# Expert weights of a two-layer trunk: tokens parked in DRAM, and two more resident places for the first expert's gate and up

## What was changed

`extra` gets two more places. One is `x` itself: in both layers SyncE copies `x` to DRAM (`x_parked`) once it is final, waits until that has landed, and loads pair 0 of the experts (half of the first expert's gate and up) into its memory; after the last weights of the layer are issued, `x` is read back, and VectorE waits for that (`x_back`) before the experts' sum is added. The other place is a joint tile `early` of `cs`, the first layer's `sm`, `sc` and `gsc`: in the second layer alone, pair 1 is loaded there, with the first five of the other places. The ring's stream loses these pairs: one in the first layer, two in the second. Expert 0 then releases one slot in the first layer and none in the second. `C_REV` moves ahead of the dead constants. Hunks that only write `sm[l][...]` for `sm[:, l, ...]` are left out.

```diff
@@ -50,16 +50,17 @@
 SB = [(i * 128, min(128, SLOTS - i * 128)) for i in range((SLOTS + 127) // 128)]
 
 
-C_ID, C_ONE, C_LOW, C_SUM, C_ROW = (i * 128 for i in range(5))
+C_ID, C_ONE, C_LOW, C_REV = (i * 128 for i in range(4))
 C_ROT = C_ONE
-C_HEAD = 640
+C_SUM = C_REV + T
+C_ROW = C_SUM + 128
+C_HEAD = C_ROW + 128
 C_COS = C_HEAD + 4
 C_SIN = C_COS + T
 C_CB1 = C_SIN + T
 C_CB0 = C_CB1 + 128
 C_SM = C_CB1 + 256
-C_REV = C_SM + T
-C_END = C_REV + T
+C_END = C_SM + T
 
 
 S_WR = 0
...
@@ -139,14 +140,15 @@
     dense = [(l, pair) for pair in range(P_QI, P_EXP)]
     if l + 1 < DEPTH:
         dense += [(l + 1, P_MOD0 + k) for k in range(KD)]
-    return dense + [(l, P_EXP + j) for j in range(3 * N_EXP) if j not in APART]
-
-
-EXTRA = 8
+    return dense + [(l, P_EXP + j) for j in range(3 * N_EXP) if j not in APART[l]]
+
+
 ROUND = RING // 3
 LATE = 1 + 4 * ROUND
 TAIL = LATE + 3
-APART = range(3 * LATE, 3 * LATE + EXTRA)
+IN_WORK, IN_X, IN_CONSTS = 8, 8, 9
+EXTRA = 10
+APART = [{**{3 * LATE + i: i for i in range(IN_WORK)}, 0: IN_X, **({1: IN_CONSTS} if l == DEPTH - 1 else {})} for l in range(DEPTH)]
 STREAM = [entry for l in range(DEPTH) for entry in stream(l)]
 AT = {entry: i for i, entry in enumerate(STREAM)}
 
...
@@ -238,10 +240,11 @@
         x = sb("x", [128, KD, T])
         h = sb("h", [128, KD, T])
         mod = sb("mod", [128, NMOD, NCOND])
-        gsc = sb("gsc", [128, 2, KD, NCOND])
-        sc = sb("sc", [128, KD, 32])
-        sm = sb("sm", [128, DEPTH, S_END])
-        cs = sb("cs", [128, C_END])
+        early = sb("early", [128, C_END + S_END + KD * 32 + 2 * KD * NCOND])
+        cs = early[:, 0:C_END]
+        sm = [early[:, C_END:C_END + S_END], sb("sm_last", [128, S_END])[:, :]]
+        sc = early[:, C_END + S_END:C_END + S_END + KD * 32].rearrange("p (k n) -> p k n", n=32)
+        gsc = early[:, C_END + S_END + KD * 32:].rearrange("p (w k n) -> p w k n", w=2, n=NCOND)
         gf = sb("gf", [128, KD])
         rms = sb("rms", [128, T])
         wi = sb("wi", [128, 3, 4])
...
@@ -309,11 +312,13 @@
         gu = mraw[:, :]
         zs_rows = carve(2304, 256)
         extra = [carve(4864 + i * PAIR, PAIR) for i in (3, 4, 5, 6, 7, 2, 1, 0)]
+        extra += [x[:, :, :].rearrange("p k t -> p (k t)")[:, 0:PAIR], early[:, C_SUM:C_SUM + PAIR]]
         hflat = h[:, :, :].rearrange("p k t -> p (k t)")
         sel = hflat[:, 0:3 * SLOTS].rearrange("p (n s) -> p n s", s=SLOTS)
         drow = [hflat[:, (6 + i) * T:(7 + i) * T] for i in range(2)] + [pads[:, i * T:(i + 1) * T] for i in range(2)]
-        rows4 = [sm[0:4, l, S_WR:S_WR + T] for l in range(DEPTH)]
+        rows4 = [sm[l][0:4, S_WR:S_WR + T] for l in range(DEPTH)]
         rows_dram = nc.dram_tensor("rows_of_tokens", [DEPTH, 4, T], F32, kind="Internal").ap()
+        x_parked = nc.dram_tensor("tokens_parked", [DEPTH, 128, KD, T], F32, kind="Internal").ap()
         hit = [hflat[:, i * T:(i + 1) * T] for i in range(2)]
         comb = hflat[:, 2 * T:3 * T]
         xs = hflat[:, 3 * T:3 * T + KD * BLK].rearrange("p (k s) -> p k s", s=BLK)
...
@@ -330,6 +335,7 @@
         part_sum, part_kept, part_turned = sem("part_sum"), sem("part_kept"), sem("part_turned")
         part_biased = sem("part_biased")
         extra_w = [sem(f"extra_w{i}") for i in range(EXTRA)]
+        x_out, x_back = sem("x_out"), sem("x_back")
         cond_in = sem("cond_in")
         start_in = sem("start_in")
         consts_in = sem("consts_in")
...
@@ -449,7 +455,7 @@
         def _(sp):
             sp.dma_start(sc[:, :, :], c_in).then_inc(cond_in, 16)
             sp.dma_start(x[:, :, :], x_in).then_inc(start_in, 16)
-            sp.dma_start(cs[:, 0:C_SUM], consts[:, 0:C_SUM]).then_inc(start_in, 16)
+            sp.dma_start(cs[:, 0:C_REV], consts[:, 0:C_REV]).then_inc(start_in, 16)
 
             def load_pages(of, w0, n, s):
                 for b in range(NB):
...
@@ -460,7 +466,14 @@
                                      src.rearrange("o p (n k) -> p (o n) k", n=n)).then_inc(s, 16)
 
             def load_extra(of, j):
-                sp.dma_start(extra[j], wstream[of * PAIRS + P_EXP + APART[j]]).then_inc(extra_w[j], 16)
+                for pair, at in APART[of].items():
+                    if at == j:
+                        sp.dma_start(extra[j], wstream[of * PAIRS + P_EXP + pair]).then_inc(extra_w[j], 16)
+
+            def take_back(of):
+
+                sp.wait_ge(x_out, (of + 1) * 16)
+                sp.dma_start(x[:, :, :], x_parked[of]).then_inc(x_back, 16)
 
             def load_part(p):
 
...
@@ -475,7 +488,8 @@
 
             load_part(0)
             parts_at = {AT[0, P_KAB]: 1, AT[0, P_V]: 2}
-            first_expert = {AT[l, P_EXP]: l for l in range(DEPTH)}
+            first_expert = {AT[l, P_EXP + min(set(range(3)) - set(APART[l]))]: l for l in range(DEPTH)}
+            after_experts = {AT[l, P_EXP + 3 * N_EXP - 1] + 1: l for l in range(DEPTH)}
             first_projection = {AT[l, P_PROJ]: l for l in range(DEPTH)}
             first_out = {AT[l, P_OUT]: l for l in range(DEPTH)}
             pages1_at = {AT[0, P_QB]: 0, AT[1, P_QI] + 4: 1}
...
@@ -485,20 +499,26 @@
                     of = first_projection[i - RING]
                     banks.wait_drained(sp, of, f"z{len(UNITS) - 1}")
                     sp.wait_ge(rows_out, (of + 1) * (16 * 5))
-                    for j in range(5):
+                    for j in (0, 1, 2, 3, 4, IN_CONSTS):
                         load_extra(of, j)
                 if i - RING in first_out:
                     load_extra(first_out[i - RING], 5)
                 if i - RING in first_expert:
                     of = first_expert[i - RING]
+                    xmix.wait(sp, of)
+                    sp.dma_start(x_parked[of], x[:, :, :]).then_inc(x_out, 16)
                     banks.wait_full(sp, of, "hs")
                     load_extra(of, 6)
+                    sp.wait_ge(x_out, (of + 1) * 16)
+                    load_extra(of, IN_X)
                     banks.wait_full(sp, of, f"x{KD - 1}.1")
                     load_extra(of, 7)
+                if i in after_experts:
+                    take_back(after_experts[i])
                 if i in parts_at:
                     load_part(parts_at[i])
                 if i == AT[0, P_V]:
-                    sp.dma_start(cs[:, C_SUM:C_END], consts[:, C_SUM:C_END]).then_inc(consts_in, 16)
+                    sp.dma_start(cs[:, C_REV:C_END], consts[:, C_REV:C_END]).then_inc(consts_in, 16)
                 if i in pages1_at:
                     if pages1_at[i] == 0:
                         sp.wait_ge(extra_in, 16 * 2)
...
@@ -510,6 +530,7 @@
                 if i >= RING:
                     sp.wait_ge(w_free, i - RING + 1)
                 sp.dma_start(ring[:, i % RING, :], wstream[l * PAIRS + pair]).then_inc(w_in[i % RING], 16)
+            take_back(DEPTH - 1)
 
 
         @block.gpsimd
...
@@ -1143,7 +1164,18 @@
                 gather(1, 0)
                 gather(1, FAR)
 
-                ws = [weights(P_EXP + i) for i in range(2)]
+                def expert_weight(e, i, rounds=0):
+
+                    j = 3 * e + i
+                    if j in APART[l]:
+                        at = APART[l][j]
+                        pe.wait_ge(extra_w[at], 16 * (1 if at == IN_CONSTS else l + 1))
+                        return extra[at]
+                    at = AT[l, P_EXP + j]
+                    pe.wait_ge(w_in[at % RING], rounds * 16 + 16 * (at // RING + 1))
+                    return ring[:, at % RING, :]
+
+                ws = [expert_weight(0, i) for i in range(2)]
                 for k in range(KD):
                     if k == 0:
                         banks.wait_drained(pe, l, f"x{KD - 1}.0")
...
@@ -1164,16 +1196,6 @@
                         last = mm(z[:, :], bc(zero[:, 0:1], [1, 128]), bc(zero[:, 0:1], [1, 512]), start=True, stop=False, skip_group_check=True)
                     last.then_inc(cleared, 1)
                     pe.wait_ge(cleared, l + 1)
-
-                def expert_weight(e, i, rounds=0):
-
-                    j = 3 * e + i
-                    if j in APART:
-                        pe.wait_ge(extra_w[APART.index(j)], 16 * (l + 1))
-                        return extra[APART.index(j)]
-                    at = AT[l, P_EXP + j]
-                    pe.wait_ge(w_in[at % RING], rounds * 16 + 16 * (at // RING + 1))
-                    return ring[:, at % RING, :]
 
                 def combine(n, last_one=False):
 
...
@@ -1243,8 +1265,10 @@
                             n = up(0)
                             down(n, 0)
                             turn_and_combine(n)
-                    pe.wait_ge(gu_done, pe.snap(seen, min_val=0, max_val=200) + 1)
-                    pe.sem_inc(w_free, 2)
+                    held = [j for j in range(2) if j not in APART[l]]
+                    if held:
+                        pe.wait_ge(gu_done, pe.snap(seen, min_val=0, max_val=200) + 1)
```

(20 more changed lines are left out.)

## The computation

```python
def trunk_layer(x, c, pos, past, ...):
    ...
    x = x + gt1 * mix
    h = rms_norm(x, g_ffn_l) * (1.0 + sc2) + sh2
    x = x + gt2 * hier_moe(h, w_rg_l, b_rg_l, w_re_l, b_re_l, w_eg_l, w_eu_l, w_ed_l)
    return x, new_rows

    def expert_block(args):
        xb, e = args
        hdn = jax.nn.silu(xb @ w_eg[e]) * (xb @ w_eu[e])
        return hdn @ w_ed[e]
```

## Baseline

| what | value |
|---|---|
| time, median of 3 runs | 1,041.22 us (1,040.82 to 1,042.69) |
| the profiled execution: its own time, its span | 1,043.06 us, 1,041.3 us |
| TensorE (PE) busy | 956.4 us, 92% of the span |
| DMA queue q1 (SyncE's and ScalarE's loads) | 314.86 MB, 76.1% of 16 engines' span |
| chain that ended last | PE 69%, DMA 14%, DVE 6%, ACT 5%, issue 3%, SyncE's queue 2% |
| a load of the ring, 1,024 KB, issue to landing | 15.1 us (median of 264) |
| the load of x at the start, 1,152 KB, issue to landing | 5.3 us |

### Profiler output for the unedited kernel

The page is one execution under the profiler, slowest core; times in us unless marked ns, Lnnn a source line. Parts: engine busy times, 40 slices in busy tenths (PEclk is TensorE's granted clock), DMA queues, the critical chain, the costliest instruction groups (busy, mean ns, idle before and its releaser), DMA issues.

```text
span 1041.3 us, 22473 instructions
## 1 busy us (share of the span) xinstructions
PE 956.4 (92%) x7820; PEld 599.9 (58%) x7821; DVE 380.0 (36%) x1086; ACT 293.4 (28%) x685; POOL 71.7 (7%) x146
## 2 busy tenths in 40 slices
PE   5999999899989997889999999999999899788996
PEld 3677777377844443444457777755786444344443
DVE  2138622323351332223342583132327133232334
ACT  2345656400222110101144465651003211111112
POOL 1022000000100000000001110000010000000000
PEclk9999999999999999979999999999999899999998
DMA  9987223999387999999989333279962499999992
GB/s 349 370 314 325 97 107 102 402 422 393 121 363 262 421 422 421 420 377 398 422 296 419 127 123 117 71 295 421 420 233 82 154 422 422 422 422 409 402 422 104
DMA packets 71694, 320.04 MB, mean 307 GB/s; under 512 B 6298, under 2 KB 32354, under 8 KB 35650
## 3 DMA queue, kind: packets, MB, share of 16 engines
q1 hardware_dynamic: 68800, 314.86, 76.1%
q10 hardware_dynamic: 2690, 3.70, 1.1%
q0 software_dynamic: 128, 0.40, 0.1%
HBM read 316.42 MB, written 2.52 MB: 306 GB/s over the span
## 4 chain that ended last, share of the span: by engine, by line
PE 69%; DMA 14%; DVE 6%; ACT 5%; issue 3%; SPq 2%; POOLq 0%; POOL 0%; ACTq 0%; DVEq 0%; PEldq 0%
PE ps L653 21%; DMA ring<-wstream 14%; PE ps L1209 10%; PE ps L785 6%; PE ps L1184 5%; PE ps L1218 5%; PE ps L1197 5%; PE ps L1121 3%; PE ps L1187 3%; SPq L472 2%; PE ps L846 1%; ACT work L1431 1%; DVE work L1647 1%; PE ps L691 1%; DVE top L1646 1%
## 5 line engine op out<-in xcount | busy, mean ns | idle before, releaser
L653 PE MATMUL ps<-h,ring 128*128 128x288 f32 x512 | 131.2, 410 | 1.0 <-ACT work L1345 1.0
L1209 PE MATMUL ps<-ring,h 128*32 128x512 f32 x896 | 115.4, 625 | 16.7 <-DMA ring<-wstream 13.7
L653 PE MATMUL ps<-work,ring 128*128 128x288 f32 x512 | 128.2, 409 | 0.0
L653 PEld LDWEIGHTS ps<-h,ring 128*128 128x128 f32 x512 | 94.9, 190 | 29.1 <-issue 4.4
L653 PEld LDWEIGHTS ps<-work,ring 128*128 128x128 f32 x512 | 96.0, 190 | 25.4
L1503 ACT ACTIVATE mraw<-ps 128x512 f32<-128x512 f32 x64 | 38.2, 597 | 238.8 <-PE ps L1209 238.3
L1883 DVE SCALAR_TENSOR_TENSOR h<-pads,rms,h 128x288 f32<-128x288 f32 x128 | 60.7, 515 | 93.1 <-issue 93.1
L1218 PEld LDWEIGHTS ps<-fold,mraw 128*128 128x128 f32 x512 | 62.8, 193 | 54.8 <-ACT mraw L1503 45.2
L1218 PE MATMUL ps<-fold,mraw 128*128 128x32 f32 x512 | 69.7, 280 | 23.8 <-PE ps L1197 17.9
L785 PE MATMUL ps<-h,ring 128*128 128x288 f32 x352 | 87.8, 408 | 0.3 <-ACT work L1374 0.3
L1891 DVE COPY yb<-ps 128x256 f32<-128x256 f32 x64 | 27.2, 424 | 166.7 <-PE ps L1197 166.7
(11 more groups left out here) (259 smaller groups left out, 1045.8 us busy)
## 6 DMA issues: line engine op xcount, KB each, us to landing
ring<-wstream SPq DMA_DIRECT2D x264, 1024.0 KB, 15.1
work<-wstream SPq DMA_DIRECT2D x16, 1024.0 KB, 21.3
work<-wstream SPq DMA_DIRECT2D x16, 512.0 KB, 11.4
work<-pages SPq DMA_DIRECT2D x32, 192.0 KB, 3.2
work<-pages SPq DMA_DIRECT2D x32, 128.0 KB, 2.2
x<-x_in SPq DMA_DIRECT2D x1, 1152.0 KB, 5.3
out_y<-h ACTq DMA_DIRECT2D x4, 288.0 KB, 2.1
cs<-consts SPq DMA_DIRECT2D x1, 834.0 KB, 10.0
```

What stands on the lines that cost most here:

```text
L653: last = mm(out, w[:, (k0 + k) * stride:(k0 + k) * stride + 128], rhs(k), start=(k == 0), stop=(k == n - 1))
L1209: last = mm(pgu[32 * c:32 * c + 32, :], xs[:, k, :], w[:, c * 512:(c + 1) * 512], start=(k < 4), stop=(k >= 4), skip_group_check=True)
```

## A guess before measuring

The prediction took the experts' DMA weight stream as the bound: only an earlier end of it would shorten the stage. Gain about 0 and a sum of 0 to 1 us gave 1,041.5 us, no change, range 1,038.5 to 1,044.5 us.

## Measured

The kernel needs nearly the same time, 0.42% more.

| | time, median | lowest to highest | executions |
|---|---|---|---|
| before | 1,041.51 us | 1,039.76 to 1,044.87 | 20 |
| after | 1,045.69 us | 1,042.13 to 1,051.17 | 20 |

The ratio is 1.0042, 95% interval 1.0030 to 1.0054: slower by 4.2 us.

What follows compares the result with a forecast made beforehand.

Steps and rivals of the forecast that it cites:

- The transfers taken out are worth nothing: Experts' weight stream, both layers: 7.4 us of transfers leave where the queue has slack; gain about 0.
- The first gate weights land just in time: First layer: load behind the parked tokens lands at 318 to 319 us, just ahead of the first expert at 319.2 us.
- the forecast's own sum: First layer: queue full until about 311 us, park to 312, landing and new issue about 313, then 5.3 us of load.
- The way back is hidden: Second layer's end: reading x back takes 2.8 us behind the last weights, done at 1021.2 us, ahead of its reader at 1026.8.
- The slower end: Whole kernel: the outcome of a slower time, chance 0.22, against 0.62 for within 0.2% and 0.16 for faster.
- strongest rival: First layer: gate weights land 2 to 4 us late, giving 1,044.5 us; chance 0.22 covers any slower end.

## Review

### Why the prediction was wrong

The forecast was no change, 1,041.5 us with a range to 1,044.5; measured were 1,045.69 us, slower by 0.42%. The cause is one wait: in the first layer TensorE stood 3.6 us before the first expert's up, because the gate weights for it may be loaded only when the tokens' write to DRAM has landed, and that write went out behind nine ring loads. With the write issued ahead of the last eight of them, about 15 us earlier, and all else of the change kept, the ratio to the kernel before was 0.9994 (95% interval 0.9976 to 1.0012); with the change in the first layer alone it was 1.0059 (1.0038 to 1.0080); in the second layer alone 0.9991 (0.9972 to 1.0010).

- **The transfers taken out are worth nothing: right.** The prediction said that the pairs leave the queue at a place where it runs dry anyway, between the releases of expert 0 and of expert 1, 7.2 us apart for 5.0 us of loads. In the profile after, the stream goes on behind expert 1 as before, and the kernel that has all three pairs taken out and no late weights (the write issued earlier) is not measurably faster: at most 2.5 us of 7.4 can have reached the end.
- **The first gate weights land just in time: wrong, and this is the step that failed.** The forecast had the write landed and the next load issued at 313 us and gave that load 5.3 us, the time of a load of x at the start of the program: 318.3 us, 0.9 us ahead of the first up at 319.2. Measured, the write was seen landed at 316.17 us in a profile that runs 1.12 us later up to here, so 315.05 on the scale of before: 2.05 us later than thought. The load took 7.73 us: 2.43 us longer. Together 4.48 us, less the 0.9 us of margin, is 3.6 us of wait, and 3.58 us is what the trace shows.
- **Why the write landed late: the ring load just ahead of it came late.** The write landed 2.7 us after that ring load, about the 2.8 us that the forecast gave its bytes. But the ring load landed 14.5 us after its issue, where the same load took 12.8 us before (13.2 with the change in the second layer alone): some 1.6 us more, at nothing in the forecast. In the second layer, with only one ring load ahead, it is the same: with the write issued 0.4 us behind it, the ring load took 6.2 to 6.5 us in four kernels; in seven places where another load followed as closely, a ring load took 4.7 to 5.1 us. So the write slowed the load that it followed; by what means no run shows. The other 0.4 us is in the forecast's own sum: that ring load landed at 310.69 us before, and 2.7 us more is 313.4, not 313. The Trainium skill, in "DMA: Bandwidth & Descriptors", section "Anatomy of one DMA — SWDGE (gpsimd) path", says for transfers issued by GpSimd that the semaphore moves only when the last byte is confirmed in the target memory, and that this can take surprisingly long when the target is HBM. On SyncE's queue no such delay shows here: seven of the eight writes landed 2.7 to 2.9 us after the load ahead of them, the eighth 3.5 us after it.
- **Why the load took longer: not settled between two neighbours.** The forecast gave it the time of a transfer alone. But a load into `work`, issued right behind the write, took 18.8 us and landed only 2.45 us after the load into `x` had gone out. And the token rows' own transfers on ScalarE's queue ran at the same time: they took 6.4 and 8.3 us, against 3.2 and 3.6 us in the kernel with the change in the second layer alone, where nothing is loaded into `x` beside them. The Trainium skill, same page, section "Issuing engines are not separate DMA queues", says that transfers issued by different engines run on the same 16 DMA engines and interleave; the rows' longer times agree. How much of the 2.43 us the rows cost the load is not shown: in the second layer the same load, behind a load into `work` and with no rows beside it, took 5.5 to 7.0 us in four kernels.
- **The way back is hidden: right.** VectorE's first addition of the experts' sum waits for TensorE as before (1.83 us in the first layer, 1.8 us in the second), not for x. The second layer's copy back landed later than the 1,021 us forecast (20.5 us from its issue at 1,004.95 gives 1,025.5), still ahead of its reader at 1,028.74.
- **The slower end was seen and priced too low in chance.** The prediction named this very wait as its strongest rival, 2 to 4 us from a longer write and from the token rows, with a time of 1,044.5 us and a chance of 0.22 for any slower end. A margin of 0.9 us that rested on three estimates, none of them measured in that place, was worth no more than an even chance.

What the prediction left out is what follows the wait. After TensorE had stood still for 3.58 us its granted clock was 0.50 from 324 to 326 us, the lower of its two levels (1.2 of 2.4 GHz), and the first up took 3.35 us, against 1.92 us at 1.00 before. From the first up to the last combination the first layer's experts took 0.8 us longer in the profile after, and 3.3 us longer with the change in the first layer alone, where the granted clock was 0.67 for the 20 us from 322 us on, against 0.91 before.

### What to carry to other kernels

A place that has to be emptied to DRAM first has a chain of its own: last use, write, landing, issue, load, landing. Add these up with the queue that stands ahead of each, and with what the write does to the load just ahead of it (here 1.5 us), and if the sum ends near the first use, issue the write as early as its data are final, ahead of the bulk loads; here one moved issue was worth 4 us. And before a load is taken out of a stream, look whether the queue runs dry just behind it: if it does, the bytes may be free already. Here 7.4 us of transfers taken out showed no gain, and can have gained at most 2.5 us.

### What the runs showed of the hardware

DMA issues from 296 to 326 us, first of the kernel after (the write, the load into `x`, the token rows), then the rows alone with the change in the second layer only:

```profile
tokens_parked<-x SPq DMA_DIRECT2D x1, 1152.0 KB, 16.8
x<-wstream SPq DMA_DIRECT2D x1, 1024.0 KB, 7.7
h<-rows_of_tokens ACTq DMA_DIRECT2D x1, 288.0 KB, 6.4
pads<-rows_of_tokens ACTq DMA_DIRECT2D x1, 288.0 KB, 8.3
```

```profile
h<-rows_of_tokens ACTq DMA_DIRECT2D x1, 288.0 KB, 3.2
pads<-rows_of_tokens ACTq DMA_DIRECT2D x1, 288.0 KB, 3.6
```

Single issues: in the first layer the last of the nine ring loads ahead of the write's place, before (issued at 297.87, no write) and after (298.99, the write 0.38 us behind it); in the second layer a ring load before (786.77) and after (792.31), and the write behind the latter (792.69):

```profile
ring<-wstream SPq DMA_DIRECT2D x1, 1024.0 KB, 12.8
ring<-wstream SPq DMA_DIRECT2D x1, 1024.0 KB, 14.5
ring<-wstream SPq DMA_DIRECT2D x1, 1024.0 KB, 4.9
ring<-wstream SPq DMA_DIRECT2D x1, 1024.0 KB, 6.5
tokens_parked<-x SPq DMA_DIRECT2D x1, 1152.0 KB, 9.0
```

- A load of 1,024 KB that went out into a queue nearly or wholly empty took 6.2 to 6.5 us when a write of 1,152 KB was issued 0.4 us behind it (five times, in four kernels), and 4.7 to 5.1 us when another load was issued 0.4 us behind it (seven times, in six kernels) or when nothing followed for 4 us (4.9 us before, 4.7 us with the first layer alone).
- From issue to landing a write of 1,152 KB to DRAM took 8.7 to 9.0 us behind one such load (second layer, four kernels) and 16.8 to 19.4 us behind several (first layer, three kernels). No run has a write on an empty queue.
- The token rows' transfers of 288 KB in the first layer took 3.2 to 4.0 us with no load into `x` beside them and 3.9 to 8.3 us beside it (three kernels). They run on queue q10 of the profile (0.59 MB in this stretch) and not on q1, as the table of the kernel before has it.
- The granted clock of the second layer from 820 to 840 us was 0.83 before, 1.00 after, 0.83 with the second layer alone and 0.91 in the two other runs with the same second layer. The layer itself took 203.2 us in one profile and 205.8 to 206.2 us in three others, with the same code. One profile's gain or loss of 2 to 3 us in such a stretch shows nothing about a change.
